# Bias tables of the attention in two places of their own, and a new order of the weight queue

### What does this kernel compute?

```python
def modulation(cvec, w_ada, b_ada):
    m = (jax.nn.silu(cvec) @ w_ada + b_ada)[..., None, :]
    return jnp.split(m, N_MOD, axis=-1)

# neighbourhood attention, one grid row of latent queries, 8 heads
s_w = jnp.einsum('bqhd,bjkhd->bhqjk', q_r, k_w).astype(jnp.float32) * ATTN_SCALE
s_w = s_w + bias[None].astype(jnp.float32)
...
s_c = jnp.einsum('bqhd,bchd->bhqc', q_r, k_ctx).astype(jnp.float32) * ATTN_SCALE
p = jax.nn.softmax(jnp.concatenate([s_w, s_c], axis=-1), axis=-1).astype(v.dtype)

def spatial_gating(u, vb, ln_g, w_s, b_s):
    vn = layer_norm(vb, ln_g).reshape(B, N // CHUNK, CHUNK, N_GROUPS_B, GROUP_CH)
    s = jnp.einsum('gpq,bnqgc->bnpgc', w_s, vn) + b_s.T[None, None, :, :, None]
    return u * s.reshape(B, N, D_GMLP)

def merge_branches(o_a, u, vb, ga, gb, P):
    o_b = spatial_gating(jax.nn.gelu(u), jax.nn.gelu(vb), P['ln_v'], P['w_s'], P['b_s'])
    m = jax.nn.sigmoid(ga) * (o_a @ P['w_pa']) + jax.nn.sigmoid(gb) * (o_b @ P['w_pb'])
    return m @ P['w_o']
```

### What was edited?

The eight bias tables leave the three-slot ring and alternate between two places of their own, at 66 KB and at 194 KB. In the queue's order only the first two tables stay ahead of `AFTER_ATT`; that slab, the first gMLP slab (4096) and the modulation slab behind it come next, then the other six tables, then the slab of columns 4608. The ring's first turn is set to 1 instead of 2, so that its last slab ends in the same slot as before. The queue waits, ahead of the first table, for TensorE's last transpose of keys, which reads a buffer at 70 KB.

```diff
-        for h in range(NH):
+        def slab_bias(h):
             slab(("bias", h), (biasT_d[h], 0, 6, 512))
+
+        for h in range(2):
+            slab_bias(h)
         AFTER_ATT = next(later)
         slab_ada(*AFTER_ATT)
         for c0 in (4096, 4608, 3072, 3584):
             slab_in(c0)
             G_ADA[c0] = next(later)
             slab_ada(*G_ADA[c0])
+            if c0 == 4096:
+                for h in range(2, NH):
+                    slab_bias(h)
...
         ring = [18, 34, 50]
-        turn16 = 2
+        turn16 = 1
         for key, _ in SLABS:
             if key == ("win", 0):
                 put(key, 116, "win0")
+            elif key[0] == "bias":
+                at = (66, 194)[key[1] % 2]
+                put(key, at, f"bias{key[1] % 2}", at)
             elif key[0] in ("wpa", "wpb"):
                 put(key, 196, "wp", "wp")
...
                 for k in FREED[key]:
                     pool.wait_ge("pe", "slab", k)
+                if key == ("bias", 0):
+
+                    pool.wait_ge("pe", "k", 7, 0)
```

### What does the profiler show before the change?

The page is one execution under the profiler, slowest core; times in us unless marked ns, Lnnn a source line. Parts: engine busy times, 40 slices in busy tenths (PEclk is TensorE's granted clock), DMA queues, the critical chain, the costliest instruction groups (busy, mean ns, idle before and its releaser), DMA issues.

```text
span 2058.0 us, 22175 instructions; the slowest of 8 cores (2047.8 to 2058.0 us)
## 1 busy us (share of the span) xinstructions
PE 1858.2 (90%) x8955; PEld 873.9 (42%) x9124; DVE 453.9 (22%) x748; ACT 339.6 (17%) x683; POOL 138.1 (7%) x141
## 2 busy tenths in 40 slices
PE   0546999787998999999899999999999999999998
PEld 0423554322444444444455444444444444444443
DVE  0421221443144121221356210100101010011024
ACT  1300211254321111011154200000000000011010
POOL 1100000001000001000001000000000000000000
PEclk9877999788999999999999999999999999999999
DMA  9999579628999877889575965556666552654747
GB/s 228 148 156 178 93 119 148 104 46 114 124 132 147 125 111 109 125 126 172 105 182 143 123 80 68 70 71 82 82 82 82 69 74 46 97 95 71 126 100 265
DMA packets 230996, 237.76 MB, mean 116 GB/s; under 512 B 3632, under 2 KB 218736, under 8 KB 226288
## 3 DMA queue, kind: packets, MB, share of 16 engines
q0 software_dynamic: 219248, 182.72, 64.6%
q1 hardware_dynamic: 10496, 45.22, 6.6%
q10 hardware_dynamic: 1152, 8.39, 1.0%
HBM read 398.03 MB, written 21.00 MB: 204 GB/s over the span
## 4 chain that ended last, share of the span: by engine, by line
PE 84%; DMA 10%; DVE 2%; issue 2%; another core or an unknown queue 2%; ACT 1%; POOL 0%; DVEq 0%; ACTq 0%; POOLq 0%
PE bank L543 57%; PE bank L826 15%; DMA big<-w_ada 5%; DMA big<-w_in 5%; PE bank L544 4%; PE bank L597 1%; DVE big L1177 1%; PE bank L524 1%; PE bank L685 1%; PE bank L536 1%; DMA big<-w_o 1%; PE bank L686 1%; PE bank L697 1%; PE bank L781 1%
## 5 line engine op out<-in xcount | busy, mean ns | idle before, releaser
L543 PE MATMUL bank<-big 128*128 128x512 bf16 x5686 | 1303.3, 378 | 29.7 <-DMA big<-w_in 14.8
L543 PEld LDWEIGHTS bank<-big 128*128 128x128 bf16 x5818 | 569.3, 98 | 699.9 <-issue 39.6
L826 PE MATMUL bank<-big 128*128 128x512 bf16 x1380 | 302.6, 379 | 2.7 <-DVE big L1326 1.2
L826 PEld LDWEIGHTS bank<-big 128*128 128x128 bf16 x1408 | 137.7, 98 | 167.6 <-issue 1.7
L1326 DVE TENSOR_TENSOR big<-bank,big 128x512 bf16<-128x512 f32 x88 | 60.9, 692 | 540.3 <-PE bank L544 538.3
L544 PE MATMUL bank<-big 128*128 128x512 bf16 x422 | 159.1, 377 | 0.9
L1014 ACT ACTIVATE big<-bank 128x512 f32<-128x512 f32 x88 | 52.5, 597 | 542.1 <-PE bank L544 542.1
L524 PE MATMUL bank<-big 128*32 128x512 bf16 x384 | 31.1, 453 | 104.8 <-DMA big<-w_ada 104.8
L1038 DVE COPY big<-bank 128x512 f32<-128x512 f32 x24 | 16.6, 690 | 326.3 <-PE bank L524 326.1
L969 ACT ACTIVATE big<-bank 128x512 bf16<-128x512 f32 x64 | 38.2, 597 | 287.6 <-PE bank L544 287.6
L1338 DVE TENSOR_TENSOR big<-bank,big 128x512 f32<-128x512 f32 x32 | 22.1, 691 | 237.7 <-ACT big L1021 229.9
(11 more groups left out here) (128 smaller groups left out, 809.4 us busy)
## 6 DMA issues: line engine op xcount, KB each, us to landing
big<-w_ada POOLq DMA_DIRECT2D x24, 2048.0 KB, 24.5
big<-w_in POOLq DMA_DIRECT2D x18, 2048.0 KB, 32.5
big<-w_gate POOLq DMA_DIRECT2D x22, 1024.0 KB, 11.7
big<-w_up POOLq DMA_DIRECT2D x22, 1024.0 KB, 15.8
big<-w_down POOLq DMA_DIRECT2D x14, 1408.0 KB, 11.9
big<-xin SPq DMA_DIRECT2D x2, 4096.0 KB, 33.6
big<-xin SPq DMA_DIRECT2D x8, 1024.0 KB, 6.0
x1s<-big ACTq DMA_DIRECT2D x8, 1024.0 KB, 4.8
```

The costliest lines, as they stand in the source:

```text
L543: T.matmul(ps, lhsT=lhs(k), rhs=rhs(k), start=(k == 0), stop=False)
L826: mm = T.matmul(ps[:, :], lhsT=actT[t // 4][:, k0 + k, (t % 4) * 128:(t % 4 + 1) * 128], rhs=w[:, k, :], start=(kk == 0 and k == 0), stop= ...
```

### How fast was the old version?

| what | value |
|---|---|
| time, median of 3 runs | 2063.72 us (2061.92 to 2064.35) |
| span of the profiled execution, slowest of 8 cores | 2058.0 us (cores 2047.8 to 2058.0) |
| TensorE (PE) matmuls, busy | 1858.2 us, 90% |
| VectorE, ScalarE, GpSimd, busy | 453.9, 339.6, 138.1 us |
| moved by DMA | 237.76 MB, mean 116 GB/s |
| chain that ended last | 84% PE, 10% DMA |
| waits of PE for w_in slabs, 300 to 1020 us | 14.8 us in 3 |
| stretch 500 to 510 us | PE busy 2.96 us, granted clock 0.67 |
| stretch 510 to 520 us | PE busy 1.89 us, granted clock 0.50 |
| stretch 530 to 540 us | PE busy 9.95 us, granted clock 1.00 |

### What happened to the run time?

The kernel now needs 0.53% less time.

The changed kernel takes 2054.01 us (median of 6 executions, 2049.27 to 2056.86), 0.9947 times the kernel before on the same chips, with a 95% interval of 0.9933 to 0.9961. That is 0.53% or about 11 us faster; the forecast was 2048.5 us, some 15 us faster, and the measured time lies 0.01 us beyond the upper end of its range, 2054.0.

A forecast was written before the change was run, and what follows sets the result against it. Where the change acts, TensorE was taken to be short of weights, not of time. 2063.7 us less 16.8, plus 1 for late tables and a little for cores that waited less, gave 2048.5 us, range 2044.5 to 2054.

The forecast's parts named there:

- The waits to be removed: At attention's end, TensorE's waits of 3.84 and 11.05 us for two slabs go, with some 1.9 us of lost clock: 16.8 us.
- What stands behind the removed wait: After attention's end, nothing further down was to shift against its slots, so the gain of 16.8 us is kept.
- The second gMLP slab: After attention: asked for near 503 us, needed 29.4 us later; the first took 26 us, so it should just hold.
- The tables: Inside attention: with two places, tables land in 7.9 us of about 9.9, margin 1.5 to 2 us; 1 us loss included.
- The way to the slower side: Inside attention: six tables each some 3.5 us late, 21 us of new waits, ending near 2068 us; slower 0.03.

### Why was the prediction right in its direction and too high in its gain?

The change makes the kernel about 11 us faster because TensorE no longer waits at attention's end for the closing modulation slab (3.84 us on core 0) and the gMLP's first slab (11.05 us). Both are now asked for some 107 and 115 us earlier, before attention. The stretch from attention's end to the end of TensorE's work on that first slab fell from 45.7 to 34.4 us, the mean of eight cores. The forecast was 15 us. What is missing is mainly a wait of 3.43 us for VectorE that the removed waits had hidden, and the lower clock behind it.

- **The waits to be removed.** The prediction said that the two waits and the clock lost behind them were worth 16.8 us on core 0. With the banks reordered as well, the stretch fell by 16.0 us on core 0 and by 15.5 us on the mean of the cores (45.7 to 30.2 us), so these waits were sized about right.
- **What stands behind the removed wait: the step that failed.** The prediction counted all 16.8 us as gained, though a wait for a transfer hides every releaser that comes earlier. Here that was VectorE, which needs 3.36 us for the last unit's reciprocal and 0.69 us for its multiply; until then it holds the PSUM bank that the first gMLP tile takes. TensorE now idles 3.43 us or a little more on every core. Seven of eight cores, and all eight in a second profile, then also run the first tile slower, for instance in 5.08 us against 3.40. With a free bank given to that tile by another order of the slab's eight banks, and nothing else changed, the stretch shrank from 34.4 us (34.7 in the second profile) to 30.2 us: 4.2 to 4.5 us, where 15 us were forecast and 11 us came. The same new order of banks in the kernel before left waits of 2.53 and 11.82 us for the slabs in place (core 0) and the stretch at 46.3 us, as VectorE there let the bank go at 505.58 us and the slab came at 518.11 us. The Trainium skill's page "Perfetto Trace Analysis", section "Matmuls", has independent groups of matmuls rotate through the banks so that emptying one overlaps the next group. The trace agrees and sharpens it: eight banks rotated, and the rotation's next bank was the one being emptied.
- **The second gMLP slab.** The prediction said that the slab, asked for near 503 us and needed 29.4 us later, would just be in time, as the first had taken 26 us with another transfer under way. It was in time, and with much to spare: no large slab was under way beside it, and it landed 13.7 to 18.4 us after the request. Its stretch is 29.5 us before, after, and even with the free bank, where it is needed 4 us sooner.
- **The tables.** The prediction put in 1 us of loss for tables that land late with two places in place of three. These waits did not come: 6.5 us to land on core 0 and 8.1 us on the slowest core, with a unit of 9.9 us to do it in. What the tables cost lies elsewhere, in the next point.
- **A cost not foreseen.** The places are free earlier than a ring slot, so the first two tables are asked for near 342 us, right behind two modulation slabs. The kernel before asked for its first table at 379.25 us. TensorE waited for the second of those modulation slabs 0.6 and 1.6 us on the mean of the cores in two profiles of the changed kernel, and never in the kernel before. With the tables asked for after the last projection slab, the wait was 0.0 us on all cores. The Trainium skill's page "DMA: Bandwidth & Descriptors", section "Rules for kernel authors", says that transfers issued by different engines run on the same 16 DMA engines and interleave; here even those of one queue share, as a transfer that was asked for later delayed an earlier one.
- **The way to the slower side.** The prediction saw it in late tables, 3.5 us each. They did not come. The danger was in half of the change: with the own places and the old order of the queue the kernel took 1.0029 times the time before (1.0001 to 1.0057) and its stretch behind attention 49.1 us, as the last table still held up the slabs behind it.

The stretch's 11.3 us, less 0.6 to 1.6 us ahead of attention, come near the 11 us measured. Attention itself was 0.3 and 1.1 us longer in the two profiles of the changed kernel, in a stretch that varied between 118.2 and 120.9 us over the cores of the kernel before. Whether the change has a part in this stays open.

### What carries over to other kernels?

Before a removed wait is counted as gained, ask what would have released the same instruction next: here a PSUM bank was let go 3.43 us after TensorE could have gone on, unseen while two slabs were late by 15 us together. When small transfers that wait for a buffer share a queue with large ones, room for the small ones did not help by itself (1.0029 times the time before); with what is ready to go put ahead of what must wait as well, the kernel took 0.9947 times the time. And asking early has its price too: on core 5 of the changed kernel two tables that are needed near 424 us were asked for at 345 us, and a slab that was needed at 382 us came 1.79 us late.

### What did the runs show of the hardware that had not been expected?

A wait of 3.43 us was enough to cost clock, but not on every core. In the first profile of the changed kernel core 0 ran the tile behind it in 3.40 us, at a granted clock of 1.00; the other seven needed 1.5 to 1.7 us more for the stretch. In the second profile all eight cores needed as much. What decides it stays open. These are slices of core 1 in the first profile (us, busy time of PE, PEld, DVE, ACT and POOL, granted clock, DMA share, GB/s):

```profile
504.00:506.00 2.00, 0.00 (x0) 0.00 (x0) 1.90 (x2) 0.00 (x0) 0.61 (x1) 1.00 0.00 0
506.00:508.00 2.00, 1.70 (x5) 0.64 (x6) 0.75 (x2) 0.00 (x0) 0.00 (x0) 0.51 0.59 75
508.00:510.00 2.00, 2.00 (x8) 0.78 (x7) 0.00 (x0) 0.00 (x0) 0.00 (x0) 0.64 1.16 168
510.00:512.00 2.00, 2.00 (x15) 1.39 (x14) 0.00 (x0) 0.48 (x1) 0.00 (x0) 1.00 1.18 162
```

The waiting engine is still shown at 1.00; when it works again, the granted clock is 0.51, which is the level of 1.2 GHz, and by the last slice it is back at 2.4 GHz. The Trainium skill's page "TensorE: Matmul & The Clock Gate", section "HAM oscillation — how this bites in real kernels", tells of waits for data after which the engine starts its next work cold. Here a wait for a PSUM bank did the same: 3.43 us of waiting cost up to 1.7 us more behind it on 15 of 16 cores in the two profiles.
